# Windowed attention of layer 1: masks by identity products on TensorE, maximum and exponential read from PSUM, copies of the transposed probabilities on ScalarE

## The diff under test

The scores of a head stay in PSUM: the masks (0 or -1e30, 128x128) are added there by products of the identity with the mask, one for a neighbour tile on the left and one for the right, so one a head in tiles 1 and 4, two in tiles 2 and 3 and none in tile 0. VectorE takes the maximum and ScalarE the exponential straight from PSUM, with the scale moved into the exponential. ScalarE, not VectorE, copies the transposes to SBUF, and the transposes use the banks that ScalarE empties. The sum with the sink and its reciprocal are taken in one step. The diff:

```diff
--- before.py
+++ after.py
@@ -350,7 +350,6 @@
             def open_quarter():
 
                 n = me.next("s_full") - 1
-                me.after("s_free", n - 3)
                 return pair[:, n % 4, :]
 
             def modulation(out, w, bias, arrived):
@@ -524,7 +523,7 @@
                     last = mm(out[:, at:at + n], q_lhs, k_ap, start=(at % 512 == 0), stop=True, skip_group_check=True)
                 last.then_inc(sem["s_full"], 1)
 
-            def attend_two(keys_of):
+            def attend_two(keys_of, masks):
 
                 out = [open_quarter() for _ in range(2)]
                 for i in range(len(keys_of(0)[1])):
@@ -532,10 +531,47 @@
                         q_lhs, keys = keys_of(r)
                         k_ap, at, n = keys[i]
                         last = mm(out[r][:, at:at + n], q_lhs, k_ap, start=(i == 0), stop=True, skip_group_check=True)
-                        if i + 1 == len(keys):
+                        if i + 1 == len(keys) and not masks:
                             last.then_inc(sem["s_full"], 1)
-
-            def heads(scores, probs_of, pT_of, tiles, v_of, between=None, by_two=False):
+                for r in range(2):
+                    for i, (at, mask) in enumerate(masks):
+                        last = mm(out[r][:, at:at + P], ident, mask, start=False, stop=True, skip_group_check=True)
+                        if i + 1 == len(masks):
+                            last.then_inc(sem["s_full"], 1)
+
+            def local_heads(scores, tiles, v_of, between=None):
+
+                turned = {}
+
+                def turn(h):
+                    pe.wait_ge(*me.due("p_ready"))
+                    out = open_a()
+                    for i in range(len(tiles)):
+                        last = tr(out[:, P * i:P * (i + 1)], probs2[:, h % 2, P * i:P * (i + 1)], ident)
+                    last.then_inc(sem["a_full"], 1)
+                    turned[h] = me.n["a_full"]
+
+                def product(h):
+                    pe.wait_ge(sem["a_free"], turned[h])
+                    out = open_d()
+                    for i, kt in enumerate(tiles):
+                        last = mm(out[:, 0:64], pT2[:, h % 2, P * i:P * (i + 1)], v_of(kt, h),
+                                  start=(i == 0), stop=(i == len(tiles) - 1))
+                    last.then_inc(sem["d_full"], 1)
+
+                scores(0)
+                scores(2)
+                turn(0)
+                for h in range(NH):
+                    if h + 1 < NH:
+                        turn(h + 1)
+                    if h % 2 == 0 and h + 4 < NH:
+                        scores(h + 4)
+                    product(h)
+                    if between:
+                        between(h)
+
+            def heads(scores, probs_of, pT_of, tiles, v_of, between=None):
 
 
 
@@ -562,16 +598,10 @@
                     last.then_inc(sem["d_full"], 1)
 
                 scores(0)
-                if by_two:
-                    scores(2)
-                else:
-                    scores(1)
+                scores(1)
                 turn(0)
                 for h in range(NH):
-                    if by_two:
-                        if h % 2 == 0 and h + 4 < NH:
-                            scores(h + 4)
-                    elif h + 2 < NH:
+                    if h + 2 < NH:
                         scores(h + 2)
                     if h + 1 < NH:
                         turn(h + 1)
@@ -706,6 +736,7 @@
                         last = tr(out[:, P * i:P * (i + 1)], qn[:, P * i:P * (i + 1)], ident)
                     last.then_inc(sem["a_full"], 1)
                     copied()
+                    mark(("odd", qt))
                     tiles = window_tiles(qt)
 
                     def scores(h):
@@ -718,11 +749,11 @@
                                 keys.append((kT2[part, h // 4, P * 5:P * 6], P * len(local), P))
                             return qT2[part, P * (h // 2):P * (h // 2 + 1)], keys
 
-                        attend_two(keys_of)
-
-                    heads(scores, lambda h: probs2[:, h % 2, :], lambda h: pT2[:, h % 2, :], tiles,
-                          lambda kt, h: (po_[:, kt, VD0 + 64 * (h // 4):VD0 + 64 * (h // 4) + 64] if kt < NT
-                                         else vctx[:, 64 * (h // 4):64 * (h // 4) + 64]), by_two=True)
+                        attend_two(keys_of, [(P * i, wmask[:, m:m + P]) for i, t in enumerate(local)
+                                             for m in ([0] if t == qt - 1 else [2 * P] if t == qt + 1 else [])])
+
+                    local_heads(scores, tiles, lambda kt, h: (po_[:, kt, VD0 + 64 * (h // 4):VD0 + 64 * (h // 4) + 64] if kt < NT
+                                         else vctx[:, 64 * (h // 4):64 * (h // 4) + 64]))
                     turn_out()
 
             def out_project():
@@ -998,13 +1029,20 @@
                     def soften(h):
                         act.wait_ge(*me.due("m_ready"))
                         bias = stat[:, 32 + h:33 + h]
-                        give(do(probs2[:, h % 2, 0:n], soft_s[:, h % 2, 0:n], ACT.Exp, bias=bias,
+                        out = pair[:, (marks[("odd", qt)]["s_full"] + h) % 4, :]
+                        give(do(probs2[:, h % 2, 0:n], out[:, 0:n], ACT.Exp, bias=bias, scale=WIN_SCALE,
                                 accum_out=sums[:, h:h + 1]), "p_ready")
                         give(do(sinks[:, h:h + 1], vecs[:, S_SINK + h:S_SINK + h + 1], ACT.Exp, bias=bias), "es_ready")
 
+                    soften(0)
+                    soften(1)
+                    copy_a(pT2[:, 0, 0:n], n)
                     for h in range(NH):
-                        soften(h)
-                        if h == 5 and qt + 1 < NT:
+                        if h + 2 < NH:
+                            soften(h + 2)
+                        if h + 1 < NH:
+                            copy_a(pT2[:, (h + 1) % 2, 0:n], n)
+                        if h == 3 and qt + 1 < NT:
                             root(8, 24)
                     copy_a(hT[:, 4:8, P * qt:P * (qt + 1)])
 
@@ -1604,15 +1642,10 @@
 
                 def turned(h):
                     dve.wait_ge(*me.due("p_ready"))
-                    if layer[0] == 0:
-                        signal("s_free")
-                    else:
-                        dve.wait_ge(*me.due("es_ready"))
+                    signal("s_free")
                     out = take_d()
                     pT_b = pT_of(h)
                     give(V.tensor_copy(pT_b, out[:, 0:int(pT_b.shape[1])]), "d_free")
-                    if layer[0]:
-                        link(tt(sums[:, h:h + 1], sums[:, h:h + 1], sinks[:, h:h + 1], ALU.add))
 
                 biggest(0)
                 biggest(1)
@@ -1658,7 +1691,8 @@
                         me.after("a_full", marks[("odd_k", kt - 1)]["a_full"])
                     k24 = k2.rearrange("p (v r n) -> p v r n", v=2, r=2)
                     give(V.tensor_copy(k24, bc(k3, 2, 2)), "k_ready")
-                sink = vecs[:, S_SINK:S_SINK + NH]
+                less_sink = sums40[:, 0:NH]
+                link(ts(less_sink, vecs[:, S_SINK:S_SINK + NH], -1.0, None, ALU.mult))
                 qn3 = qn.rearrange("p (h n) -> p h n", h=NH)
 
                 def queries(qt, part):
@@ -1686,26 +1720,30 @@
                     tiles = window_tiles(qt)
                     n = P * len(tiles)
 
-                    if qt == 0 or qt == 4:
-                        parts = [(0, P, P)] if qt == 0 else [(0, 2 * P, 0), (2 * P, P, P)]
-                    else:
-                        parts = [(0, n, P if qt == 1 else 0)]
-
                     def biggest(h):
                         out = take_quarter()
-                        s_ = soft_s[:, h % 2, :]
-                        for i, (at, w, m_at) in enumerate(parts):
-                            ins = stt(s_[:, at:at + w], out[:, at:at + w], WIN_SCALE, wmask[:, m_at:m_at + w],
-                                      ALU.mult, ALU.add)
-                            if i + 1 < len(parts):
-                                link(ins)
-                        give(ins, "s_free")
-                        link(V.tensor_reduce(stat[:, 32 + h:33 + h], s_[:, 0:n], AX.X, ALU.max))
-                        give(ts(stat[:, 32 + h:33 + h], stat[:, 32 + h:33 + h], sink[:, h:h + 1], -1.0,
-                                ALU.max, ALU.mult), "m_ready")
-
-                    heads(biggest, lambda h: pT2[:, h % 2, 0:n], att_o2,
-                          (lambda h: queries(qt + 1, h)) if qt + 1 < NT else None)
+                        link(V.tensor_reduce(stat[:, 32 + h:33 + h], out[:, 0:n], AX.X, ALU.max))
+                        give(ts(stat[:, 32 + h:33 + h], stat[:, 32 + h:33 + h], -WIN_SCALE, less_sink[:, h:h + 1],
+                                ALU.mult, ALU.min), "m_ready")
+
+                    def summed(h):
+                        dve.wait_ge(*me.due("p_ready"))
+                        dve.wait_ge(*me.due("es_ready"))
```

(15 more changed lines are left out.)

## What the kernel has to compute

```python
def window_attn(q, k, v, k_ctx, v_ctx, sink):
    ...
    def one(bi):
        ...
        valid = (jnp.abs(qpos[:, None] - kpos[None, :]) <= D_WINDOW) & (kpos >= 0)[None, :] & (kpos < t)[None, :]
        s_loc = jnp.einsum('bqkgd,bskd->bkgqs', qi, ki).astype(jnp.float32) * scale
        s_loc = jnp.where(valid, s_loc, NEG_INF)
        s_ctx = jnp.einsum('bqkgd,bpkd->bkgqp', qi, k_ctx).astype(jnp.float32) * scale
        s = jnp.concatenate([s_loc, s_ctx, jnp.broadcast_to(sk, s_loc.shape[:-1] + (1,))], axis=-1)
        p = jax.nn.softmax(s, axis=-1)
        o = jnp.einsum('bkgqs,bskd->bqkgd', p[..., :span].astype(v.dtype), vi)
        return o + jnp.einsum('bkgqp,bpkd->bqkgd', p[..., span:span + p_len].astype(v.dtype), v_ctx)
```

## Baseline

| | |
|---|---|
| median of 3 runs | 4327.21 us |
| the profiled execution, and its span | 4323.5 us, 4320.9 us |
| busy in the span: PE, PEld, DVE, ACT | 87%, 67%, 77%, 29% |
| layer 1's attention over its five tiles | about 2527 to 2700 us of the span |
| busy in 2590 to 2624 us (tile 2): PE, PEld, DVE, ACT | 24.49, 19.99, 27.17, 12.68 of 34 us |

### One profiled run, no edit

One profiled execution on the slowest core, in us unless ns is written; L12 is line 12 of the kernel. 1 busy time (PEld: TensorE's weight loads), 2 busy tenths in 40 slices (PEclk: granted clock), 3 DMA queues, 4 the chain that ended last, 5 costly groups with the idle time before them and its releaser, 6 DMA issues. The chain is left out here.

```text
span 4320.9 us, 51290 instructions
## 1 busy us (share of the span) xinstructions
PE 3748.5 (87%) x17467; PEld 2912.4 (67%) x17467; DVE 3316.7 (77%) x6040; ACT 1257.3 (29%) x1998; POOL 1927.3 (45%) x1290
## 2 busy tenths in 40 slices
PE   7986578899569999999998957886569999999997
PEld 1445255434458999999997545453458999999997
DVE  0116564487988999999999167299879999999998
ACT  1121122100563333333332123100553333333332
POOL 0000000001586777777876000000686777778875
PEclk9997689899789999999999856898789999999999
DMA  6210000232369999999998210111369999999997
GB/s 250 83 62 5 2 1 20 107 144 101 92 184 350 405 402 406 405 403 404 404 404 311 83 41 1 49 40 39 97 185 359 402 404 403 406 402 403 407 405 306
DMA packets 319360, 1013.07 MB, mean 234 GB/s; under 512 B 24062, under 2 KB 122366, under 8 KB 296728
## 3 DMA queue, kind: packets, MB, share of 16 engines
q0 software_dynamic: 152512, 571.76, 33.8%
q1 hardware_dynamic: 166744, 440.06, 27.0%
HBM read 958.16 MB, written 53.56 MB: 234 GB/s over the span
## 5 line engine op out<-in xcount | busy, mean ns | idle before, releaser
L1268 POOL DMA_INDIRECT arena<-in_peer_v,picked x512 | 829.5, 1620 | 228.8 <-issue 123.4
L1268 POOL DMA_INDIRECT arena<-in_peer_u_rows,picked x512 | 771.0, 1506 | 328.4 <-DVE dots L1850 200.5
L798 PE MATMUL pair<-h_hi,u_hi 128*128 128x384 f32 x2048 | 688.7, 336 | 30.9 <-issue 30.9
L798 PE MATMUL pair<-h_hi,u_lo 128*128 128x384 f32 x2048 | 687.9, 336 | 0.0
L798 PE MATMUL pair<-h_lo,u_hi 128*128 128x384 f32 x2048 | 687.5, 336 | 0.0
L1870 DVE SCALAR_TENSOR_TENSOR gate<-arena,act,gate 128x1024 f32<-128x1024 f32 x512 | 641.3, 1281 | 6.6 <-DVE act L1862 6.6
L1850 DVE CUSTOM_DVE_ANT_0 arena<-arena 128x1024 f32<-128x1024 f32 x512 | 613.1, 1221 | 17.1 <-DVE dots L1856 17.1
L1227 POOL TENSOR_TENSOR arena<-arena 128x256 f32<-128x256 f32 x192 | 283.5, 1508 | 353.4 <-DVE arena L1818 353.2
L798 PEld LDWEIGHTS pair<-h_hi,u_hi 128*128 128x128 f32 x2048 | 386.6, 189 | 39.3 <-issue 34.5
L798 PEld LDWEIGHTS pair<-h_lo,u_hi 128*128 128x128 f32 x2048 | 386.4, 189 | 4.8
L1057 ACT ACTIVATE u_hi<-ring 128x2048 fp32r<-128x2048 f32 x128 | 245.5, 1919 | 488.2 <-DMA ring<-in_peer_u 488.2
(11 more groups left out here) (302 smaller groups left out, 5859.6 us busy)
## 6 DMA issues: line engine op xcount, KB each, us to landing
ring<-in_peer_u SPq DMA_DIRECT2D x128, 1024.0 KB, 7.9
ring<-in_peer_v SPq DMA_DIRECT2D x128, 1024.0 KB, 9.3
routing<-arena SPq DMA_DIRECT2D x24, 2048.0 KB, 8.7
arena<-routing SPq DMA_DIRECT2D x64, 768.0 KB, 9.0
ring<-in_w_ada SPq DMA_DIRECT2D x12, 2048.0 KB, 7.9
ring<-in_w_ada POOLq DMA_DIRECT2D x12, 2048.0 KB, 8.2
ring<-in_peer_wq SPq DMA_DIRECT2D x8, 2048.0 KB, 7.9
ring<-in_w_in SPq DMA_DIRECT2D x6, 2048.0 KB, 8.2
```

The lines of the kernel that those rows point to most:

```text
L798: last = mm(pair[:, j, 0:TD], R(u[b][:, P * (KD * j + k):P * (KD * j + k + 1)]), R(h[:, k, :]), start=(k == 0 and i == 0), stop=(k == KD - ...
L1268: pool.indirect_dma_start(gathered[:, b, :], None, rows, bass.IndirectOffsetOnAxis(picked[:, n:n + 1], 0)).then_inc(sem[f"row_in{b}"], 16)
```

## Measured

About level: a run takes 0.42% less time than it did.

The changed kernel takes 4311.3 us (median of 7 runs, 4305.63 to 4312.84) against 4327.21 us in the same comparison; the ratio is 0.9958, with a 95% interval of 0.9948 to 0.9968. The profiled execution took 4308.76 us, its span 4307.0 us.

A forecast was written before the change was run, and what follows sets the result against it. TensorE was taken to set the pace of layer 1's attention once VectorE was relieved. The tile terms summed to -21 us at the higher clock and +9 us at the lower, weighed to -5 us: 4322 us, range 4306 to 4337 us.

The forecast's parts named there:

- VectorE leads, and what the attention gains reaches the end: Layer 1's attention, some 165 of 4327 us, runs alone; VectorE is busy 27.17 of 34 us in tile 2.
- The relief is 1.38 us a head at 512 keys, and ScalarE has room for the copies: VectorE loses two 0.69 us passes a head, 22 us over tiles 2 and 3; ScalarE is over half idle.
- TensorE then sets the pace: In layer 1's attention, VectorE is left with about 16 us of work a tile, so TensorE becomes the limit.
- A mask costs 0.54 us at the lower clock and 0.32 at the higher: Two TensorE matmul instructions a mask, priced like 128x128 transposes; 48 masks add 15 to 26 us in all.
- lengthen the start of a tile by up to 4.3 us: Masks extend the 3.78 us of scores for four heads at a tile's start, before the first transpose.
- the term for tiles 2 and 3: Each tile gains about 4 us with TensorE at the higher clock, loses about 8 us at the lower.
- the other tiles: Tile 0 gains 3 us; tiles 1 and 4 gain 2 to 5 us each.
- the case that had the best chance: Kernel time stays within 0.2% of before: chance 0.46, against 0.36 for faster and 0.18 for slower.
- A denser TensorE should be granted more: TensorE's clock rises above 0.50 to 0.60, but chain waits let it fall again; a little over the middle.
- The way to the other side: TensorE stays at the lower clock, 26 us of masks on the path exceed VectorE's relief; time 4336 us.

## Review

### Why the prediction was right, and why its sum was too small

**The main cause.** The kernel got 15.9 us faster (4327.2 to 4311.3 us) because VectorE, which set the pace of layer 1's attention, was relieved of work; of the two passes that it lost, the copies of the transposes are enough for the whole gain. A step here is the time from one head's result to the next. Before, VectorE worked back to back through a step of 3.13 us at 512 keys, and was busy for 28.9 of the 38.8 us of a tile of queries; after, it is busy for 17.9 of 34.9 us and a step that it sets takes 1.84 us. Over the attention its busy time fell by 45.7 us (124.0 to 78.3) and the time by 16.0 us (167.1 to 151.1). With only the copies of the transposes taken off VectorE and TensorE's old order of issue kept (the sum and its reciprocal in one step, as in the change), the kernel took 4312.4 us, 0.38% less than before, as much as the whole change with its 0.42%. VectorE's own step was 2.41 us there, and the first latent tile took 32.0 us where it had taken 34.7, with TensorE at the lower clock in both. The other half adds nothing to that as the change arranges it. With the change's new order of issue, the copies alone gave 4327.3 us and the masks and PSUM reads alone 4323.2 us, against 4329.0 us for the kernel before in the same comparison: almost nothing. Neither half was tried with the product issued ahead of the scores.

**Where the rest of the 45.7 us went.** Part became idle time of VectorE, which now waits on the way from exponential over transposes and copy to product: it waited 27.5 us for products before it could scale a result, and 6.0 us before the change. Another part was given back by the order of TensorE's queue: the change puts the scores and masks of the next two heads between a wait for an exponential and a product, which in tile 2 then starts 1.75 us after its input is ready. That step grew from 3.14 to 4.11 us while its neighbour fell from 3.13 to 1.84. With the product issued first, the attention took 142.0 us and the kernel 4299.7 us, so the order cost 9.1 us, 6.0 of them in the waits for the first result of each tile. Leaving the masks out altogether saved less, 5.2 us, net of the lower clock that came with it (0.63 for 0.69 over the attention).

**"VectorE leads, and what the attention gains reaches the end"** was right: the medians fell by 15.9 us and the attention in the profiled executions by 16.0 us.

**"The relief is 1.38 us a head at 512 keys, and ScalarE has room for the copies"** was right. ScalarE went from 57.8 to 76.1 us of the attention, with the copy of 512 columns at 0.60 us. VectorE kept 17.9 us of work in tile 2 and not the 16 us forecast, because the stretch of 34 us that the forecast was read from ends 4.3 us before the tile does.

**"TensorE then sets the pace"** was half right. VectorE came to wait 27.5 us for products, but TensorE itself still waited 28.4 us for exponentials. The waits show no single engine in the lead: a head's way goes through all three.

**"A mask costs 0.54 us at the lower clock and 0.32 at the higher"** was near: eight mask instructions, four masks, took 2.07 us and 1.16 us, so 0.52 and 0.29 us. What failed is what I let them do. I had them lengthen the start of a tile by up to 4.3 us; in tile 2 the first transposes came 1.7 us later after the tile's start (8.32 for 6.63 us) and the first result only 0.6 us later (12.46 for 11.86 us). The second pair of scores and masks already ran at a higher clock (1.48 and 1.16 us), and the first maximum no longer waited for a masking pass of 0.69 us.

**The step that failed** is the term for tiles 2 and 3: a gain of about 4 us each at the higher clock, a loss of about 8 us each at the lower, mixed with the other tiles to a total of -5 us. Those tiles ran at 0.74 and 0.75, half-way between the two levels, where the term gives a loss of 2 us each; they gained 3.9 and 3.0 us. The difference, 10.9 us, is nearly all that lies between the forecast of 4322 us and the measured 4311.3 us. For the other tiles I had 3 us for tile 0 and 2 to 5 us each for tiles 1 and 4, and measured 1.7, 4.3 and 3.0 us. I took the in-order queue as full and the masks as added in whole; in fact TensorE was busy for 27.5 of 34.9 us in tile 2, no longer than before. So the direction was forecast for the right reason, but the measured change of -0.42% fell beyond the case that had the best chance (0.46 for within 0.2%), and 4311.3 us lies 5 us from the lower end of the range.

**"A denser TensorE should be granted more"** was right (0.70 to 0.75 in tiles 1 to 4, where it had 0.50 to 0.64). But a higher clock without the relief gives nothing: with the mask products added to the kernel before, the clock in tile 2 rose from 0.59 to 0.67 and the kernel got slower, 4334.7 us against 4329.0 in the same comparison, with VectorE's steps unchanged to 0.01 us. And relief without a higher clock gives something: the context tile, at the lower clock throughout before and after, went from 27.1 to 25.4 us. Once VectorE waits for TensorE, the clock counts as well. With the masks left out of the changed kernel, two tiles of the same work took 31.45 us at 0.72 and 33.53 us at 0.65. How much of the 16.0 us came with the clock stays open. The way to the other side, TensorE at the lower clock with 26 us of masks on the path, did not come about.

### What to carry to other kernels

When an engine sets the step, read the distance between two starts of the same instruction: the work taken off shortens that step, and what the next limit is decides how much of it arrives; here 16 of 46 us did. When work moves between engines, look again at the order of every in-order queue: an independent product should stand behind no wait that it does not need, and two lines exchanged were worth 9 us of attention here, more than leaving out all the masks. Test each half of a change in the order that suits it, since in the change's order the copies, which can give the whole gain, looked worthless, and the half that keeps the scores in PSUM made the kernel 0.45% slower in the other's order.

### What was not expected of the hardware

A bare semaphore increment in VectorE's queue is not free. Where the release of a quarter of PSUM is an increment of its own, ahead of the sum with the sink, VectorE sits idle for 0.19 us in front of the sum; from the waits of the kernel after (2531 to 2682 us):

```profile
DVE sums L1733 <- DVE stat L1726: 5.2, 28, 0.2
```

The columns are the total in us, the times and the longest.

Where the release rides on the masking pass (copies on ScalarE, masks on VectorE, old order), the idle time is gone. The first step of tile 2, in which VectorE otherwise works back to back in both runs, is then 2.41 us and not the 2.56 us that it is with the increment by itself and the new order, and the first step of tile 0 1.61 us and not 1.76. The two runs differ in the order as well, so the 0.15 us is an estimate of the price. If each of the 40 heads paid it, it would be up to 6 us of the 16.8 us of attention between the two runs (168.0 - 151.2), though in tile 2 all but 0.1 us of the difference lies in the first result and in the step of the scores.

VectorE paid next to nothing for reading its maximum from PSUM: 692 ns for 512 columns, where it was 686 ns from SBUF. Its plain copy does pay: 691 ns from PSUM and 428 ns from SBUF. The Trainium skill, page "VectorE: DVE Perf Modes", section "Why PSUM operands drop a tier", says that a float32 operand in PSUM holds VectorE to its single rate. The same page's section "The perf-mode tier table (the rule you actually need)" has the reduction at single rate from either memory. By both, the trace agrees.
